# Samples' bias replicas ahead of the key gathers, later first loads of merge, four store buffers, and one block with named waits

**Profiler page.** How to read it: one execution, slowest core, us unless ns; L and a number is a source line. 1 busy time by engine, 2 the same in 40 slices (tenths; PEclk the granted TensorE clock), 3 DMA queues, 4 the chain that set the end, 5 groups by cost and what they waited for, 6 DMA issues and landing times. The chain is left out here.

```text
span 2791.7 us, 31143 instructions
## 1 busy us (share of the span) xinstructions
PE 2624.3 (94%) x11618; PEld 1444.6 (52%) x11618; DVE 1849.4 (66%) x3866; ACT 830.7 (30%) x1365; POOL 48.8 (2%) x66
## 2 busy tenths in 40 slices
PE   7999999999999999999999988989999868999998
PEld 5634444444544545454545445544555546676653
DVE  5307889987787989887979899328993014445533
ACT  4222233322233233333342433422121342232220
POOL 0000000000000000000000000010000200000000
PEclk9999999999999999999999999999999988999999
DMA  7211111111111111110101000042325849554315
GB/s 212 55 23 46 47 45 40 35 49 39 41 32 37 49 32 37 31 47 27 44 24 40 31 26 25 17 159 84 110 103 122 226 194 286 167 171 139 125 38 31
DMA packets 212150, 215.30 MB, mean 77 GB/s; under 512 B 76192, under 2 KB 198688, under 8 KB 208352
## 3 DMA queue, kind: packets, MB, share of 16 engines
q1 hardware_dynamic: 204384, 153.13, 19.1%
q0 software_dynamic: 7072, 60.18, 6.7%
q10 hardware_dynamic: 544, 0.00, 0.0%
HBM read 157.56 MB, written 55.72 MB: 76 GB/s over the span
## 5 line engine op out<-in xcount | busy, mean ns | idle before, releaser
L860 PE MATMUL attn_ps_r<-xnT,early 128*128 128x424 f32 (+2 forms) x2544 | 1020.8, 541 | 30.1 <-ACT early L702 16.5
L860 PEld LDWEIGHTS attn_ps_r<-xnT,early 128*128 128x128 f32 x2544 | 454.9, 190 | 455.4 <-issue 446.0
L116 DVE TENSOR_SCALAR_CACHE_REDUCE early<-early 128x384 uint8<-128x384 f32 (+13 forms) x448 | 661.0, 1476 | 11.0
L1166 PE MATMUL samp_ps_r<-xnT,early 128*128 128x424 f32 (+1 forms) x720 | 259.4, 523 | 8.1 <-PEq L89 6.2
L721 ACT ACTIVATE attn_probT<-attn_ps_p 128x512 f32<-128x512 f32 (+1 forms) x288 | 151.4, 571 | 381.7 <-PE attn_ps_p L905 381.6
L1724 PE MATMUL merge_ps_y<-merge_w_out,merge_merged 128*128 128x512 f32 (+1 forms) x544 | 234.9, 592 | 0.0
L702 ACT ACTIVATE early<-attn_ps_r 128x424 f32<-128x424 f32 (+1 forms) x135 | 70.5, 522 | 455.8 <-PE attn_ps_r L860 454.8
L1166 PEld LDWEIGHTS samp_ps_r<-xnT,early 128*128 128x128 f32 x720 | 137.8, 192 | 127.5 <-issue 124.7
L781 DVE SCALAR_TENSOR_TENSOR early<-attn_relu,early 128x512 f32<-128x512 f32 (+3 forms) x266 | 182.1, 685 | 31.7 <-ACT attn_relu L738 4.3
L890 PE MATMUL attn_ps_s<-kT,qT 64*128 64x512 f32 (+3 forms) x640 | 160.2, 582 | 23.1 <-DVE early L814 18.0
L738 ACT ACTIVATE attn_relu<-attn_ps_s 128x1024 f32<-128x1024 f32 (+3 forms) x152 | 136.2, 916 | 113.4 <-PE attn_ps_s L937 75.2
(11 more groups left out here) (234 smaller groups left out, 2228.8 us busy)
## 6 DMA issues: line engine op xcount, KB each, us to landing
rest_t<-early SPq DMA_DIRECT2D x144, 212.0 KB, 2.0
early<-in_w_in SPq DMA_DIRECT2D x102, 256.0 KB, 3.3
early<-in_x_prompt SPq DMA_DIRECT2D x16, 512.0 KB, 3.7
merge_x<-in_x_prompt SPq DMA_DIRECT2D x8, 1024.0 KB, 4.9
out_y_prompt<-merge_y POOLq DMA_DIRECT2D x16, 512.0 KB, 4.5
rest_t<-early SPq DMA_DIRECT2D x36, 208.0 KB, 2.1
merge_ga<-rest_t SPq DMA_DIRECT2D x7, 1024.0 KB, 10.7
merge_gc<-rest_t SPq DMA_DIRECT2D x7, 1024.0 KB, 9.2
```

The costliest lines, as they stand in the source:

```text
L116: self.v.done(self.nc.vector.tensor_scalar(self.hits, self.x, limit, None, ALU.is_ge, ALU.add, accum_out=self.counts[:, n:n + 1]))
L860: ins = nc.tensor.matmul(ps_r[:, 0:width], w_rest[:, n % 2, k, :], c.xnT[:, k, t0:t0 + width], start=(k == 0), stop=(k == KC - 1))
L1166: ins = nc.tensor.matmul(ps_r[:, i % 2, 0:width], w_rest[:, (slot0 + j) % 2, k, :], c.xnT[:, k, t0:t0 + width], start=(k == 0), stop=(k == ...
```

**Starting point.**

| what | before |
|---|---|
| time, median of 3 runs (lowest to highest) | 2796.79 us (2795.78 to 2797.23) |
| time of the profiled execution | 2793.88 us |
| its span | 2791.7 us |
| PE busy | 2624.3 us, 94% |
| DVE busy | 1849.4 us, 66% |
| ACT busy | 830.7 us, 30% |
| POOL busy | 48.8 us, 2% |
| mean granted clock of TensorE | 0.983 |
| prompt's attention ends, samples begin, on PE | 1823.4, 1829.57 us |
| samples end, merge begins, on PE | 2299.97, 2310.69 us |

**Computes.**

```python
xn = rmsnorm(x, norm_gain)
h = jnp.einsum('btd,dn->btn', xn, w_in)
cb, cc, cu, cz, q, k, v, az, iq, ik, iw, gc, ga = split_cols(h)
y_conv = cb * short_conv(cc * cu, conv_prev, conv_w)[0] * silu(cz)
# indexer: s = sum_h iw * relu(iq . ik); the 256 best causal keys are kept
sel = indexer_select(iq, iw, kidx, q_pos, 256)
y_attn = sparse_attend(q, kg, vg, sel, q_pos) * silu(az)   # softmax with ALiBi
m = sigmoid(gc) * (y_conv @ w_up_conv) + sigmoid(ga) * (y_attn @ w_up_attn)
y = rmsnorm(x + m @ w_out, final_gain)
```

**Modification.** All four stages now stand in one block. Each engine waits at the start of a stage for the named semaphores of the stage before it that it depends on, and all semaphores are cleared once, behind the block. In the samples' stage GpSimd issues the replicas of pairs 2 and 3 ahead of the gathers that wait for the projections' end; the stores of the projections go round four buffers from step 32 on; and SyncE waits until two pairs are weighed before it loads merge's first tensors. The diff without the lines that only change their indent, cut:

```diff
-    @contextmanager
-    def round(self):
-        with self.nc.Block() as block:
-            yield block
+    def clear(self):
         for s in self.sems:
             self.nc.gpsimd.sem_clear(s)
         self.nc.all_engine_barrier()
...
# the prompt's attention
+            act.wait_ge(c.positions_placed, 1)
+            for sem, count in c.norm_stored:
+                act.wait_ge(sem, count)
+            act.wait_ge(c.weights_spread, 16 * DB)
...
+            for sem, count in c.norm_stored:
+                dve.wait_ge(sem, count)
+            dve.wait_ge(c.weights_spread, 16 * DB)
...
+            pe.wait_ge(c.queries_kept, 8)
+            pe.wait_ge(c.first_weights, 32)
...
# the samples' attention
-        w_rest, rest, hits = c.w_rest, c.rest, c.hits[0:ST]
+        w_rest, hits = c.w_rest, c.hits[0:ST]
+        rest = c.early[:, 2 * D:2 * D + 4 * CHUNKS[0][1]].rearrange("p (s t) -> p s t", s=4)
...
+        ps_r = m.psum("ps_r", [P, 2, 512])
         ps_t = m.psum("ps_t", [P, 2, 4, P])
         ps_i = m.psum("ps_i", [P, 2, 512])
         ps_s = m.psum("ps_s", [P, 2, 512])
-        ps_r = m.psum("ps_r", [P, 2, 512])
...
+        buffers = [i % 2 if i < FOUR_HELD else i % 4 for i in range(len(steps))]
+        stores = [buffers[:i].count(buffers[i]) for i in range(len(steps))]
...
-                    sp.dma_start(rest_out[g][n][:, LEAD + t0:LEAD + t0 + width], rest[:, i % 2, 0:width]
-                                 ).then_inc(rest_stored[i % 2], 16)
+                sp.dma_start(rest_out[g][n][:, LEAD + t0:LEAD + t0 + width], rest[:, buffers[i], 0:width]
+                             ).then_inc(rest_stored[buffers[i]], 16)
...
             sp.wait_ge(biased, 1)
+            sp.wait_ge(weighted, 2 * (NC + 1))
             up_a = c.early[:, 0:4 * D].rearrange("p (k n) -> p k n", k=4)
...
-                sp.wait_ge(att_out, 16 * NKV)
-                sp.wait_ge(first_in, 16 * (NKV + 2))
...
+            pool.wait_ge(*c.prompt_done)
...
             replicate(0)
             replicate(1)
-                pool.wait_ge(rest_done, len(steps))
-                keys(2)
-                values(1)
             pool.wait_ge(added, 1)
             replicate(2)
             pool.wait_ge(added, 2)
             replicate(3)
+            pool.wait_ge(rest_done, len(steps))
+            keys(2)
+            values(1)
             pool.wait_ge(weighted, NC + 1)
             keys(3)
...
+            for sem, count in c.weight_waits:
+                pe.wait_ge(sem, count)
             project_rest(0, RESTS[0])
+            pe.wait_ge(*c.prompt_done)
             turn_idx(0)
...
-                        if i >= 2:
-                            act.wait_ge(rest_stored[i % 2], 16 * (i // 2))
+                    if i == FOUR_HELD:
+                        act.wait_ge(biased, 1)
+                    if stores[i]:
+                        act.wait_ge(rest_stored[buffers[i]], 16 * stores[i])
...
# merge
+            sp.wait_ge(*c.samples_done)
+            sp.wait_ge(*c.samples_out)
             load_gate_a(0)
...
+            pe.wait_ge(*c.samples_done)
+            pe.wait_ge(*c.first_bands)
             up(0, 0)
...
+            act.wait_ge(*c.first_bands)
             gate_attention(0)
...
+            dve.wait_ge(*c.samples_done)
+            dve.wait_ge(*c.first_bands)
             gate(0)
...
+        with nc.Block() as block:
+            program = Program(nc, ctx, block)
...
+            stage_tokens(nc, c, a, program)
+            stage_merge(nc, c, a, program)
+        program.clear()
```

More of the change, by code:

```diff
@@ L61, in done, with __init__, sem @@
         self.eng.wait_ge(self.sem, self.n)
+class Program:
+    def __init__(self, nc, ctx, block):
+        self.nc, self.ctx, self.block, self.sems = nc, ctx, block, []
+    def sem(self, name):
+        self.sems.append(self.ctx.enter_context(self.nc.semaphore(name)))
+        return self.sems[-1]
+    def clear(self):
+        for s in self.sems:
+            self.nc.gpsimd.sem_clear(s)
+        self.nc.all_engine_barrier()
 class Stage:
-    def __init__(self, nc, ctx, name):
-        self.nc, self.ctx, self.name, self.sems = nc, ctx, name, []
+    def __init__(self, nc, ctx, program, name):
+        self.nc, self.ctx, self.program, self.name = nc, ctx, program, name
     def sb(self, name, shape, dt=F32):
@@ new lines, in stage_norm, with _, load, store @@
+        block = program.block
+        @block.sync
+        def _(sp):
+            def load(t):
+                if t >= XBUF:
+                    sp.wait_ge(normed, t - XBUF + 1)
+                sp.dma_start(x_in[0:rows(t), t % XBUF, :], x_of(t)).then_inc(x_ready[t % XBUF], 16)
+            def store(t):
+                s, n = t % 2, rows(t)
+                sp.wait_ge(evacuated, t + 1)
+                ko, vo, io = outs_of(t)
+                sp.dma_start(ko, kv[0:n, s, 0:P]).then_inc(stored[s], 16)
+                sp.dma_start(vo, kv[0:n, s, P:2 * P]).then_inc(stored[s], 16)
+                sp.dma_start(io, ik[0:n, s, 0, :]).then_inc(stored[s], 16)
+            load(0)
+            sp.dma_start(gain[:], a["norm_gain"][0:1, :].to_broadcast([P, D])).then_inc(gain_in, 16)
+            load(1)
+            sp.dma_start(wk[:, :, 0:KVW], win[:, :, O_K:O_K + KVW]).then_inc(wk_in, 16)
+            sp.dma_start(wk[:, :, KVW:KEYED], win[:, :, O_IK:O_IK + IKW]).then_inc(wk_in, 16)
+            load(2)
+            load(3)
+            for k in range(N + 2):
+                if at(k) and at(k + XBUF):
+                    load(k + XBUF)
+                if k == 4:
+                    sp.dma_start(w_q[0], win[:, :, O_IQ:O_IQ + NI * ID]).then_inc(w_idx_in, 16)
+                if 6 <= k < 6 + G:
+                    g = k - 6
+                    for half in range(NKV):
+                        col = O_Q + half * G * HD + g * HD
+                        sp.dma_start(w_q[1][:, :, g * P + half * HD:g * P + (half + 1) * HD],
+                                     win[:, :, col:col + HD]).then_inc(w_att_in, 16)
+                if k == 9:
+                    for q in range(QT):
+                        sp.dma_start(table[q::QT, :], a["page_table"].rearrange("b j -> j b"),
+                                     allow_slow_non_contiguous=True).then_inc(tabled, 16)
+                if k == 10:
+                    sp.wait_ge(zeroed, 1)
+                    for g in (R_C, R_U):
+                        sp.dma_start(rest_out[g].rearrange("n p t -> p n t")[:, :, 0:LEAD],
+                                     zeros[:].rearrange("p (n t) -> p n t", t=LEAD)).then_inc(leads, 16)
+                if at(k - 2):
+                    store(k - 2)
+            sp.wait_ge(evacuated, N)
+            for b in range(DB):
+                sp.dma_start(a["iw_scratch"][b].rearrange("h t -> t h"), iws[b * DT:(b + 1) * DT, :],
+                             allow_slow_non_contiguous=True).then_inc(iw_out, 16)
+            sp.wait_ge(normed, N)
+            for n in range(2):
+                sp.dma_start(c.w_rest[:, n], win[:, :, O_IQ + n * P:O_IQ + (n + 1) * P]).then_inc(w_first, 16)
+            for s in range(2):
+                sp.wait_ge(stored[s], 48 * ((N + 1 - s) // 2))
+            sp.wait_ge(leads, 32)
+            sp.wait_ge(tabled, 16 * QT)
+            sp.wait_ge(w_first, 32)
+            sp.wait_ge(iw_out, 16 * DB)
@@ new lines, in _, with turn, project, turn_keys @@
+        @block.tensor
+        def _(pe):
+            def turn(t):
+                n = rows(t)
+                pe.wait_ge(normed, t + 1)
+                if t >= 2:
+                    pe.wait_ge(kept, t - 1)
+                for k in range(KC):
+                    last = nc.tensor.transpose(ps_t[:, t % 2, k, 0:n], xn[0:n, t % 2, k * P:(k + 1) * P],
+                                               c.ident[0:n, 0:n])
+                last.then_inc(turned, 1)
+            def project(t):
+                s = t % 2
+                pe.wait_ge(kept, t + 1)
+                if t >= 2:
+                    pe.wait_ge(evacuated, t - 1)
+                for k in range(KC):
+                    last = nc.tensor.matmul(ps_kv[0:rows(t), s, 0:KEYED], xnT_of(t)[:, k, :], wk[:, k, :],
+                                            start=(k == 0), stop=(k == KC - 1))
+                last.then_inc(projected, 1)
+            def turn_keys(t):
+                s, n = t % 2, rows(t)
+                pe.wait_ge(evacuated, t + 1)
+                if t >= 2:
+                    pe.wait_ge(k_kept, t - 1)
+                nc.tensor.transpose(ps_kt[:, s, 0, 0:n], kv[0:n, s, 0:P], c.ident[0:n, 0:n])
+                nc.tensor.transpose(ps_kt[:, s, 1, 0:n], ik[0:n, s, :, :].rearrange("p a d -> p (a d)"),
+                                    c.ident[0:n, 0:n]).then_inc(k_turned, 1)
+            pe.wait_ge(ident_made, 1)
+            for k in range(2, N + 4):
+                if at(k - 2):
+                    turn(k - 2)
+                if k == 3:
+                    pe.wait_ge(wk_in, 32)
+                if at(k - 3):
```

(279 more changed lines are left out.)

2175 lines of the change are left out of this document (912 added, 1263 removed).

**Estimate beforehand.** The prediction took TensorE, busy 94% of the span, as the bound, so only its standing time could be won. Its terms, 17 + 3 + 2 - 4 + 2.5 + 6 + 3.5 - 5 + 3 = 28 us of some 2797, gave 2768 us, range 2757 to 2779.

**After the run.** Run time went down by 1.0%.

The changed kernel takes 2765.79 us (median of 4 runs, 2763.85 to 2771.97) against 2796.28 us: a ratio of 0.9896, with a 95% interval from 0.9879 to 0.9913, so 30.5 us or 1.0% less.

What follows compares the result with a forecast made beforehand.

Steps and rivals of the forecast that it cites:

- its terms for the samples' stretch: Samples' attention after the projections: 17 and 3 us won on keys, 4 us charged for merge's loads, 3 us of clock returned.
- those for the projections and the boundary before them: Projections and the second block boundary: about 2 us won by four store buffers and 6 us by named waits.
- The about 20 MB: Data asked for from the end of the remaining projections on, in a stretch where the DMA engines are 80% busy.
- The replicas ahead take 17 of the 19.8 us away: Samples' attention: replicas asked some 40 us sooner let the last pair's keys land about when wanted, winning 17 of 19.8 us.
- 3 of the 6.3 us for the third pair's keys go: Samples' attention: 3 of 6.3 us won; these keys still can't be asked for before the projections end.
- Four store buffers win about 2 us: Projections: four buffers cover stores sharing the DMA with replicas, which already held ScalarE for 11.5 us; about 2 us won.
- Merge's later loads take 4 us back from the last values: End of the samples: merge's delayed first loads compete with the last values, charged at 4 us.
- The boundaries give 2.5, 6 and 3.5 us: Block boundaries costing TensorE 3.8, 6.2 and 10.7 us: named waits win 2.5, 6 and about 3.5 us.
- Clearing at the end costs 5 us: End of the kernel: semaphore clearing moves there and costs about 5 us, estimated from the boundaries' length.
- Fewer waits give back about 3 us of clock: TensorE: 16 transposes took 3.77 instead of about 2.2 us after two long waits; fewer waits return about 3 us.
- the way to the slow side: Replicas throttle projections' stores until TensorE stands, delayed loads hold up merge: over 30 us, about 2805 us; slower chance 0.03.

**Why the prediction was right.**

The main cause of the 30.5 us is what the DMA engines carry during the last gathers of the samples' stretch, and in which order. Before, the bias replicas of the last two pairs stood ahead of the last pair's keys and ran at about 210 GB/s, merge's first 3 MB ran beside the gathers, and TensorE stood 19.8 us for the last pair's keys and 6.3 us for the third pair's. With both out of the stretch the gathers alone moved 390 to 490 GB/s, the two waits became 0 and 1.4 us, and the samples from the end of the projections on took 99.2 us in place of 123.8. The prediction named these waits and this cause, and its 2768 us (its sum gives 2769) lies 2.2 us from the measured 2765.8. That the number came out so close is partly luck. By the stretches of the two profiled executions its terms for the samples' stretch (19 us with the clock) won 24.6, those for the projections and the boundary before them (8 us) won 4.8, and the end cost 7.7 in place of 5: the errors offset one another. The about 20 MB that it put into the samples' stretch were 28.7 MB by the trace; they do not enter its sum.

- *The replicas ahead take 17 of the 19.8 us away.* All of that wait went, and 2.3 us for ScalarE took its place, so 17.5 us were won. With only the replicas put back behind the third pair's keys and the second pair's values, the wait was 17.6 us again and the kernel took 2777.9 us; the DMA's rate fell from over 400 to about 210 GB/s as long as replicas ran. So a replica holds up the gathers behind it for about twice what its bytes would cost as a gather. Why these transfers are that slow was not tried; each reads a row of the bias for eight heads.
- *3 of the 6.3 us for the third pair's keys go.* 4.9 went, by the wait in front of merge's first loads: without this wait the third pair's keys cost 6.5 us again, with gathers and loads together at about 300 GB/s for 27 us. The loads are issued by SyncE, the gathers by GpSimd. The Trainium skill (DMA: Bandwidth & Descriptors, "Issuing engines are not separate DMA queues") says that transfers run on the same 16 DMA engines and interleave, whichever engine starts them; the trace agrees, with the gathers at about 240 GB/s beside the loads and some 425 without. The same page ("Where 436 GB/s comes from") gives 358 GB/s a core as what binds loads from DRAM; here, with one core at work, gathers from DRAM alone held some 425, so the measurement decides.
- *Four store buffers win about 2 us.* Whether they win depends on a block of weights. Up to the end of the projections the changed kernel and two variants of it, which differ from it only later, took 348.0, 343.6 and 349.7 us in their profiled executions, where the single block with the rest of the change undone took 346.7: the block of weights landed 30.6, 26.3 and 32.1 us after its issue, and TensorE waited 3.3, 0 and 4.8 us for it. With the replicas behind the keys it landed in 22.7 us, and the four buffers did win: the projections took 342.7 us. Without the four buffers the change loses 14 us by the medians: with two, TensorE stood 11.6 us for a store, and the kernel took 2779.8 us. The prediction named this, together with a late start of merge, as the way to the slow side, and asked more than 30 us of the two; the stores are worth 11.6 us with two buffers, and merge's first matmuls wait 4.2 us in the single block whether its loads come early or late. The new order alone, with two buffers in the old four blocks, gained 20.0 us in the samples' stretch, lost 12.3 in the projections, and came out 8 us faster.
- *Merge's later loads take 4 us back from the last values.* They took nothing: no wait for values shows in the changed kernel. The prediction gives no working for this charge.
- *The boundaries give 2.5, 6 and 3.5 us.* Near: the first wait shrank by 3.0 us, and the single block alone shows 6 us up to the end of the projections and 2.6 us in merge. There the first matmuls wait 6.5 us less, but the second, which wait for the convolution, 2.5 us more; they start 3.7 us sooner behind the samples' end than before, as the prediction had it, and about 1 us of this is lost again later.
- *Clearing at the end costs 5 us.* It costs 7.7: the single block clears 140 semaphores behind the last operation where the old last block cleared 36, so (14.2 - 6.5) / 104 is about 75 ns each. With 56 of them cleared early the end shrank by 3.9 us and the kernel took 2761.9 us. The estimate had been read from the lengths of the boundaries. So the single block with its waits is worth little by itself: alone it took 2791.6 us, 6 us under the kernel before.
- *Fewer waits give back about 3 us of clock.* Right. From the end of the projections to the end of the samples, the windows of PE before and after are:

```profile
2176.15:2299.97 123.82, 93.07 (x865) 63.68 (x863) 14.12 (x25) 55.86 (x94) 14.14 (x14) 0.86 0.73 232
```

```profile
2173.97:2273.17 99.20, 90.40 (x865) 61.50 (x863) 14.12 (x25) 55.28 (x94) 9.49 (x10) 0.97 0.67 247
```

The columns are the stretch, its length, the busy time and instructions of PE, PEld, DVE, ACT and POOL, the granted clock, the DMA's share and GB/s. The same 865 matmuls took 93.07 us at a granted clock of 0.86 of TensorE's 2.4 GHz, and 90.40 us at 0.97: 2.7 of the 24.6 us come from the clock, and 21.9 from time in which TensorE stood.

**What to carry to other kernels.**

When an engine waits for a transfer, look at what else the DMA engines carry in that stretch and how fast: here a rate of 200 to 300 GB/s with the engines fully busy, beside 425 with gathers alone, said that what stood ahead of the gathers or ran beside them was slow, and that moving it elsewhere was worth more than its bytes. Moving it costs there, so give the transfers of that place their slack in the same change; the order by itself earned 8 us, the later loads and the four buffers without it 13.7, and together they make most of the 30 us (the buffers and the loads were not tried one by one without the order). A barrier that is taken out moves its clearing of semaphores to where it may be on the path: clear them on an idle engine once their last reader has passed.

**What was not expected.**

A single store of about 212 KB, which landed in 1.9 us without replicas beside it, was held up for over 20 us beside them (ScalarE waited 21.2 us for it with two buffers), and a 512 KB block of weights took 26 to 32 us, against about 23 with the replicas behind the keys. The prompt's attention, which is the same in all kernels of one block, ended between 1821.0 and 1826.0 us of the span in their profiled executions, and the profiled execution of the changed kernel (2771.97 us), 6 us above its median, has the latest of these ends. Why they differ stays open.
